# Sums over later pages in two attention layers: VectorE's one run of fifteen additions becomes GpSimd additions spread over two or three steps

### What is the reference?

```python
# layer 0 (stick-breaking)
log_keep = jnp.where(past, jax.nn.log_sigmoid(-z), 0.0)
log_between = lax.cumsum(log_keep, axis=z.ndim - 1, reverse=True) - log_keep
w = jnp.where(past, jnp.exp(jax.nn.log_sigmoid(z) + log_between), 0.0)
# layer 1 (FoX)
cum = lax.cumsum(log_f.astype(jnp.float32), axis=1)
decay = cum[..., pos][..., None] - cum[..., None, :]
p = jax.nn.softmax(jnp.where(visible, z + decay, -jnp.inf), axis=-1)
```

### What was edited?

The additions move from VectorE to GpSimd, behind its product of a step: in layer 0 eight behind step 65 and seven behind step 66, in layer 1 five behind each of steps 61, 62 and 63. VectorE keeps layer 0's end of the soft-plus and the memset, now in its step 64 where it was 65. Layer 0's four `sum_keys` and `add_sums` go from steps 66 to 69 to steps 67 to 70; layer 1's stay at 64 to 67.

```diff
-            CUM = SCORED + 2 if fox else PER_TURN + 2
+            CUM = SCORED + 2 if fox else PER_TURN + 3
...
-            SUMS = NPAGE - 1 if fox else NPAGE + 1
+            SUMS = 0 if fox else 2
+            LATER_FIRST, LATER_STEPS = (CUM - 3, 3) if fox else (CUM - 2, 2)
...
                     def sum_keys(c):
                         if c == 0:
                             wait_copied(pe, of_quad[QUADS - 1])
-                            pe.wait_ge(s_cd, SUMS)
+                            pe.wait_ge(s_added, NPAGE - 1)
...
-                    def sums_of_later_pages():
-                        if fox:
-                            dve.wait_ge(s_lf, 16 * UNITS // LF_UNITS)
-                            dve.wait_ge(s_later, 16)
-                        else:
-                            dve.wait_ge(s_ca, 3)
-                            step(nc.vector.scalar_tensor_tensor(...))
-                            step(nc.vector.memset(later[:, :, NPAGE - 1, :], 0.0))
-                        for n in range(NPAGE - 2, -1, -1):
-                            step(nc.vector.tensor_tensor(later[:, :, n, :], summand[:, :, n + 1, :], later[:, :, n + 1, :], ALU.add))
+                    def soft_plus_end():
+                        dve.wait_ge(s_ca, 3)
+                        step(nc.vector.scalar_tensor_tensor(...))
+                        step(nc.vector.memset(later[:, :, NPAGE - 1, :], 0.0))
...
-                        if N == CUM - 1:
-                            sums_of_later_pages()
+                        if not fox and N == LATER_FIRST - 1:
+                            soft_plus_end()
...
+                    def sums_of_later_pages(part_of_steps):
+                        if part_of_steps == 0:
+                            if fox:
+                                pool.wait_ge(s_lf, 16 * UNITS // LF_UNITS)
+                                pool.wait_ge(s_later, 16)
+                            else:
+                                pool.wait_ge(s_cd, SUMS)
+                        share = -(-(NPAGE - 1) // LATER_STEPS)
+                        for k in range(part_of_steps * share, min(NPAGE - 1, (part_of_steps + 1) * share)):
+                            n = NPAGE - 2 - k
+                            if k >= 1:
+                                pool.wait_ge(s_added, k)
+                            nc.gpsimd.tensor_tensor(later[:, :, n, :], summand[:, :, n + 1, :], later[:, :, n + 1, :], ALU.add)\
+                                .then_inc(s_added, 1)
+                        pool.wait_ge(s_added, min(NPAGE - 1, (part_of_steps + 1) * share))
...
+                        if 0 <= N - LATER_FIRST < LATER_STEPS:
+                            sums_of_later_pages(N - LATER_FIRST)
```

More of the change, by code:

```diff
@@ L1440, in attention @@
                 [sem(f"dc_values{j}_{l}") for j in range(V_SLOTS)]
+            s_added = sem(f"dc_later_added_{l}")
             s_qd, s_ks, s_rows = sem(f"dc_queries_{l}"), sem(f"dc_scores_{l}"), sem(f"dc_scores_copied_{l}")
@@ L1834, in copy_scores @@
                         last.then_inc(s_td, 1)
-                    def sums_of_later_pages():
-                        if fox:
-                            dve.wait_ge(s_lf, 16 * UNITS // LF_UNITS)
-                            dve.wait_ge(s_later, 16)
-                        else:
-                            dve.wait_ge(s_ca, 3)
-                            step(nc.vector.scalar_tensor_tensor(out=part[:, :, :, :], in0=score[:, :, :, :], scalar=0.0,
-                                                                in1=part[:, :, :, :], op0=ALU.max, op1=ALU.add))
-                            step(nc.vector.memset(later[:, :, NPAGE - 1, :], 0.0))
-                        for n in range(NPAGE - 2, -1, -1):
-                            step(nc.vector.tensor_tensor(later[:, :, n, :], summand[:, :, n + 1, :], later[:, :, n + 1, :], ALU.add))
+                    def soft_plus_end():
+                        dve.wait_ge(s_ca, 3)
+                        step(nc.vector.scalar_tensor_tensor(out=part[:, :, :, :], in0=score[:, :, :, :], scalar=0.0,
+                                                            in1=part[:, :, :, :], op0=ALU.max, op1=ALU.add))
+                        step(nc.vector.memset(later[:, :, NPAGE - 1, :], 0.0))
                         assert done[0] == SUMS
```

### What does the profiler show before the change?

How to read it: one execution, slowest core, us unless ns; L and a number is a source line. 1 busy time by engine, 2 the same in 40 slices (tenths; PEclk the granted TensorE clock), 3 DMA queues, 4 the chain that set the end, 5 groups by cost and what they waited for, 6 DMA issues and landing times. The chain is left out here.

```text
span 2830.5 us, 49710 instructions
## 1 busy us (share of the span) xinstructions
PE 2698.7 (95%) x18940; PEld 2516.8 (89%) x18940; DVE 1396.8 (49%) x2105; ACT 938.3 (33%) x1553; POOL 1012.4 (36%) x647
## 2 busy tenths in 40 slices
PE   8989978899999999999999999787999999999998
PEld 7977756699999999999999777566999999999998
DVE  3168878744333333333552566776443333333345
ACT  4148866622111112111321476354222111111112
POOL 2136657612222222222221466575122222222221
PEclk9999989899999999999999999899999999999999
DMA  4123214311111111111111443243111111111111
GB/s 154 49 66 103 86 35 118 104 60 45 45 45 45 51 53 45 45 45 51 44 49 38 121 128 90 70 140 106 60 45 45 45 45 48 56 45 45 45 45 68
DMA packets 176338, 185.31 MB, mean 65 GB/s; under 512 B 30326, under 2 KB 165967, under 8 KB 175860
## 3 DMA queue, kind: packets, MB, share of 16 engines
q1 hardware_dynamic: 173580, 172.66, 19.8%
q10 hardware_dynamic: 2448, 9.44, 1.0%
q0 software_dynamic: 144, 1.05, 0.1%
HBM read 173.24 MB, written 10.04 MB: 65 GB/s over the span
## 5 line engine op out<-in xcount | busy, mean ns | idle before, releaser
L484 PE MATMUL psum<-x_hi,w_hi 128*128 128x344 f32 x2688 | 576.5, 323 | 9.8 <-POOL w_lo L535 7.3
L484 PE MATMUL psum<-x_lo,w_hi 128*128 128x344 f32 x2688 | 570.3, 320 | 0.0
L484 PE MATMUL psum<-x_hi,w_lo 128*128 128x344 f32 x2688 | 568.0, 320 | 0.0
L484 PEld LDWEIGHTS psum<-x_hi,w_hi 128*128 128x128 f32 x2688 | 450.1, 188 | 12.2 <-issue 9.4
L484 PEld LDWEIGHTS psum<-x_lo,w_hi 128*128 128x128 f32 x2688 | 454.7, 189 | 0.0
L484 PEld LDWEIGHTS psum<-x_hi,w_lo 128*128 128x128 f32 x2688 | 448.5, 188 | 0.0
L1128 POOL TENSOR_TENSOR act_lo<-gate,act_hi 128x1032 fp32r<-128x1032 f32 x44 | 106.4, 2417 | 702.0 <-ACT act_hi L1086 702.0
L938 POOL TENSOR_TENSOR w_lo<-raw,w_hi 128x2048 fp32r<-128x2048 f32 x44 | 203.5, 4625 | 421.2 <-ACT w_hi L934 421.2
L1141 DVE TENSOR_TENSOR xT<-psum,xT 128x1032 f32<-128x1032 f32 x168 | 206.9, 1232 | 261.6 <-PE psum L484 257.4
L2095 POOL TENSOR_SCALAR rows<-rows,stat 128x128 f32<-128x128 f32 (+7 forms) x128 | 219.8, 1727 | 147.3 <-DVE stat L1806 146.7
L1149 DVE TENSOR_TENSOR a_pad<-psum,rstd 128x1032 f32<-128x1032 f32 x44 | 54.2, 1233 | 384.4 <-PE psum L484 384.4
(11 more groups left out here) (259 smaller groups left out, 4237.1 us busy)
## 6 DMA issues: line engine op xcount, KB each, us to landing
kpage<-in_cache_k_dram SPq DMA_DIRECT2D x256, 128.0 KB, 2.0
vpage<-in_cache_v_dram SPq DMA_DIRECT2D x256, 128.0 KB, 2.0
raw<-in_ffn_w_a_dram SPq DMA_DIRECT2D x22, 1024.0 KB, 5.2
raw<-in_ffn_w_b_dram SPq DMA_DIRECT2D x22, 1024.0 KB, 5.2
raw<-in_ffn_w_down_dram SPq DMA_DIRECT2D x22, 1024.0 KB, 4.9
raw<-in_w_qkv_dram SPq DMA_DIRECT2D x10, 1024.0 KB, 5.2
ncum<-ncum_scratch ACTq DMA_DIRECT2D x16, 512.0 KB, 4.0
raw<-in_w_o_dram SPq DMA_DIRECT2D x6, 1024.0 KB, 5.0
```

What stands on the lines that cost most here:

```text
L484: last = nc.tensor.matmul(out[:, c, 0:NG], w[:, k, cols], r(k)[:, c * NG:(c + 1) * NG], start=(k == 0 and part == 0), stop=(k == kt - 1 an ...
```

### How long did it take before?

| What | Value |
|---|---|
| time, median of 3 runs | 2832.91 us (2830.5 to 2833.17) |
| the profiled execution's own time | 2832.23 us |
| its span | 2830.5 us |
| TensorE matmul busy, of the span | 2698.7 us (95%) |
| VectorE busy | 1396.8 us (49%) |
| GpSimd busy | 1012.4 us (36%) |
| ScalarE busy | 938.3 us (33%) |

### What did the forecast say?

The order of each engine's program, not one engine's throughput, was taken to bound the kernel; 2832.91 - 2 (layer 0) + 2 (layer 1) gave about 2833 us, with 2825 to 2839 in 8 cases of 10.

### What happened to the run time?

Run time stayed within half a per cent, up by 0.31%.

| | before | changed |
|---|---|---|
| time, median of 9 runs each | 2833.24 us | 2841.67 us |
| lowest to highest | 2830.5 to 2834.44 us | 2840.51 to 2843.43 us |
| profiled execution: own time, span | 2832.23, 2830.5 us | 2841.67, 2839.8 us |

The changed kernel is slower: ratio 1.0031, 95% interval 1.0022 to 1.0039, about 8.4 us. The time lies above the range of the prediction.

A forecast was written before the change was run, and what follows sets the result against it.

The forecast's parts named there:

- The place of the additions: Both layers: fifteen additions on GpSimd, 0.48 us each, 7.3 us in all, stand ahead of products that TensorE waits for.
- the first wrong step: Layer 1: additions move step 64's transposes from 1764.75 to about 1772; next steps start some 3 us late, 2 us slower.
- about 7 were forecast: Layer 1, transposes at 1764.75: three times 2.4 us of additions on GpSimd move them to about 1772.
- Win back one: Layer 1, steps behind the late transpose: VectorE no longer blocked until 1770, so one of some 3 us is won back.
- the second wrong step: Layer 0: additions hold step 66's product until about 381 and step 67's until about 387, yet the layer is 2 us faster.
- nearly all that there was to win: Both layers: TensorE idles 5.09 us in layer 0 and 3.12 us in layer 1, 8.2 us together.
- 2 us of work that comes later: Layer 0: the key products come a step later, so about 2 us of TensorE's work moves behind the additions.
- The backlog is caught up because VectorE bound the steps behind: GpSimd catches up within a few steps, VectorE rid of 12.7 us: 2825 us; faster by over 0.2% had chance 0.25.
- Slowed by VectorE's traffic: GpSimd's additions are slowed by VectorE's traffic, giving 2839 us; slower by over 0.2% had chance 0.22.

### Why was the prediction wrong?

The prediction said 2833 us: 2 us won in layer 0 and 2 lost in layer 1. Measured was 2841.67 us, 8.4 us slower than before. The main cause is layer 1, whose change alone, with layer 0 put back, costs 6.6 us (3.1 to 8.2 by the interval): GpSimd's queue had no free time there, so its additions and a slowed product brought the rows of step 64 8.6 us late, and TensorE then worked at half its clock. The rest is layer 0, whose change alone, with layer 1 put back, costs 4.3 us (1.4 to 6.5): moving the key products by one step cost about 6 us where 2 were counted. In the changed kernel's own trace layer 0 falls back 2.5 us (its steps 62 to 78) and layer 1 6.2 us (58 to 72).

- **The place of the additions was judged rightly.** It said that they stand on GpSimd ahead of products that TensorE waits for. With every addition of layer 1 made twice the kernel took 2849.22 us, which is 8.5 us more than the changed kernel's loss, for 15 x 0.52 = 7.8 us more of GpSimd's time. So more of GpSimd's time there is on the path one for one, within what the runs can tell.
- **Layer 1, the first wrong step: that the next steps start only 3 us late, for 2 us lost.** An addition cost 0.52 us instead of 0.48, 0.6 us for the fifteen. The product of step 64 took 1.45 us instead of 0.60, while VectorE ran a subtraction with two inputs in SBUF. GpSimd worked from 1758.97 to 1780.23 us with no pause above 0.1 us, so all of this came through: 15 x 0.52 and 0.85, about 8.6 us. The transposes of step 64 came 8.6 us late (1776.26 against 1764.75, less 2.9 by which layer 1 began later), where about 7 were forecast. The largest term was not in the prediction, the clock: TensorE's work from the transposes of step 64 to those of step 65 took 4.4 us before, without its waits, and 6.8 after, most of it at a granted clock of 0.50 (the values' products 2.40 us instead of 1.31). So the transposes of step 65 came 6.7 us late, where 3 were forecast. The share of the clock is read from one execution; no run changed the clock alone.
- **"Win back one" was right, but not enough.** In the trace the layer was 7.6 us further behind at step 64 than at step 58, and 6.2 at step 72. In the four kernels with layer 1's change 1.4 to 1.8 us were won back there.
- **Layer 0, the second wrong step: 2 us won.** The additions did take longer than forecast (5.02 and 4.53 us, 9.6 instead of 7.3, two of them 1.32 us beside a subtraction of VectorE). But alone, with the key products where they were, they made the kernel 3.5 us faster: 2829.75 against 2833.21. That gain is hardly TensorE's idle time, in which the prediction saw nearly all that there was to win: from the wait for step 66's rows to the first key product its waits came to 12.2 us, against 12.8 before. Its work was faster: from 386.0 to 392.9 us the granted clock was 1.00, where it had been 0.50, and the first key product took 1.25 us instead of 2.05.
- **What was priced wrongly is the one step by which the key products moved.** The prediction counted 2 us of work that comes later. With that step taken back and all else as changed, the kernel took 2835.6 us instead of 2841.67, about 6 us less by the ratios to the kernel before. In the traces the two kernels are 6.3 us apart at step 78, counted from step 62. About 3.6 of these arise by step 68 (an estimate from one execution each, with 2 us for the key product that the changed kernel has still to do): the first key product no longer fills the place where TensorE waits for step 67's rows (1.86 and 0.50 us), and runs at clock 0.51 behind that wait. This clock did not come each time: with layer 1 put back, the same layer 0 ran there at 1.00 and was 1.7 us further ahead at step 68. About 2.6 arise behind step 68: the last subtraction stands on VectorE ahead of step 73's scan of 1024 keys and waits 2.54 us there for TensorE, which then waits 1.15 for the scan and runs at clock 0.50 from 409.80 to 413.20; and the fetch of the value pages begins 2.5 us later (405.84 against 403.32). How much each of these costs was not measured. Moved alone, in the kernel before, the key products cost 2.2 us (0.3 to 5.4 by the interval), with the same loss behind step 68.
- **The rivals that it named.** "The backlog is caught up because VectorE bound the steps behind" fails in layer 1, where GpSimd, with casts of queries and keys between its products, was the one that had no room; in layer 0 the additions alone did win 3.5 us. "Slowed by VectorE's traffic" was a part, not the main cause: 28 of the thirty additions took 449 to 467 ns, the other two 0.87 us more each, and the product of step 64 0.85 more. The upper end of the range, 2839, had no place for a clock that falls behind a longer wait.

One addition took 453 ns on GpSimd and 291 ns on VectorE, 1.6 times. The Trainium skill, "GPSIMD Engine Reference", section "Engine selection", calls GpSimd about twice as slow as VectorE for elementwise operations with two inputs; the trace agrees in direction, with a smaller factor. The Trainium skill, "GPSIMD Engine Reference", section "Key points", says that GpSimd contends for its SBUF interfaces with VectorE's instructions that have two SBUF inputs; the trace agrees, with the product of step 64 at 1.45 us instead of 0.60 beside such an instruction.

### What carries over to other kernels?

Work that leaves a blocked engine is no gain if it lands ahead of something that the bounding engine waits for: look at the receiving engine's queue in those very steps, not at its share of the whole (36% here). Two parts of one change should be timed apart: here GpSimd's additions in layer 0 won 3.5 us, and the step by which the products were moved with them lost more. A short wait of TensorE can have a second price in the granted clock behind it, to be read off the stretch after the wait, in more than one execution.

### What was not expected of the hardware?

The same additions on GpSimd took 449 to 460 ns in layer 1; in layer 0 two of fifteen took 1.32 us. After TensorE had been busy 2.36 of 6.8 us, its granted clock was 0.50 in the next 6.8 us, though it worked for 5.64 of them; products of the same shape took 2.40 us instead of 1.31. Two executions with the same work in layer 0 and nearly the same waits (1.86 and 0.50 us, 1.66 and 0.50 us) had a granted clock of 0.51 behind them in the one and 1.00 in the other.
